# A window of the running mean on VectorE, wide products in the last up stage, and another order inside wide products

## The chip, the cores and the metric

One core of a Trainium2 chip runs the whole program. The metric is the device time of one execution in microseconds (us), the median of several runs.

## What is computed

The program is a five-layer network on 256 positions of width 1024, in float32. Four layers come from the first block (attention of three kinds, then a feed-forward stage of width 2752 with a causal convolution over 3 positions), one from the second block (a mixer, then a feed-forward stage of width 2816). What matters here:

```python
def pool_mixer(u, w_pool, pool_scale):      # u: 512 channels in 4 groups of 128
    for g, w in enumerate((2, 4, 8, 16)):
        mean = (c_g[:, 1:] - lagged) / count        # trailing mean over w positions
        outs.append(mean - uf[:, :, g * 128:(g + 1) * 128])
    mixed = jnp.einsum('bsgc,gcd->bsgd', pooled, w_pool)

def conv_gated_ffn(h, w_up, conv_w, conv_b, w_down):
    u = conv(h @ w_up) + conv_b
    gate, val = jnp.split(u, 2, axis=-1)
    return (silu(gate) * val) @ w_down
```

The second block's feed-forward stage convolves the gate half alone and uses a gelu in place of the silu.

## The kernel before

**Split products.** Every float32 operand of a product is held as two parts in TensorE's float32r form: a high part, which is the value rounded (`w_hi`, `h_hi`, `act_hi`), and a low part, which is what the rounding left (`w_lo`, `h_lo`, `act_lo`). A product is high by high, high by low and low by high. `product` (L1721) issues these as three matmuls of 256 columns for each tile of K (128 rows of the contraction): L1727, L1728, L1729. `wide_product` (L1732) and `wide_outputs` (L1759) use that the high and the low part of the moving operand lie beside each other in `h_both` and `act_both`: for each tile of K one matmul of 256 columns with the low weights (L1737, L1764), then one of 512 columns with the high weights (L1738, L1765). The upper half of the 512-column PSUM bank then holds high by low, and has to be added to the lower half afterwards.

**Where wide products are used.** In the four down stages of the first block all whole tiles of K go wide. In the up stages a chunk is a gate tile and a value tile of 128 outputs each, with 8 tiles of K; `is_wide` (L277) makes chunks 10 to 19 of the 22 (`WIDE_UP`, L73) wide in the first four layers, and none in the second block (`ffn == 4`).

**Weights.** SyncE loads 1 MB chunks into `w_raw` (three buffers), ScalarE rounds each into `w_hi` (L405, five slots), VectorE subtracts for `w_lo` (L943). Both do so between their other steps, at places written out by hand (`split_to`, `ahead`), some chunks ahead of TensorE. The semaphore `lo_ready` counts finished chunks.

**An up stage.** TensorE fills the banks `pj[slot]` and `val_bank[slot]` of chunk j, three slots in turn (RING). `step` on ScalarE (L854) starts the convolution with bias and last tap (L877), splits a weight chunk and applies the activation (L881). `step` on VectorE (L1449) adds the other two taps (L1494), splits a weight chunk, and multiplies gate and value (L1511 in the first block; L1514 in the second, where the value is read from its bank). `split_act` on POOL (L1690) makes the high and low part of the result (L1699, L1702). In a wide chunk ScalarE first copies the banks' upper halves to `tmp` (L865) and VectorE adds the lower halves into `u_sb` (L1486); the taps then read `u_sb`. A bank goes back to TensorE by `bank_free`, counted once per chunk, with the last tap, or in the second block with the product. The down stage begins with 19 of the 22 tiles of K for its first two outputs (`early`, L2334), and needs the last three tiles after that. In the second block the down stage uses `product`.

**The mixer of the second block.** Two chunks hold the four pooling groups; VectorE puts them into `u_sb`. POOL then computes the four windows one after the other (L1640 to L1653): for window w, log2(w) doubling steps, each a small copy (L1644) and an add (L1645), then the first 16 positions by a table of counts (L1648), the rest by 1/w (L1649), minus the token (L1651), and the high and low part (L1652, L1653). Between the windows it issues the DMAs of the bias tables. Beside it the attention over four pairs of heads runs in two groups of two. In each, VectorE takes the scores (`take_scores`), divides (`divide`, L1064 and L1070) and makes low parts (`mix_low`, L1101), ScalarE does the exponentials (L475) and copies, and TensorE fills the time with projections. In the second group (`beside` with `k == 0`, L2047) TensorE waits for all POOL steps before the products of the pooled groups:

```python
pe.wait_ge(pooled, POOL_STEPS)
```

## Time and profile before

| | us |
|---|---|
| median of 3 runs | 1489.89 (1489.51 to 1492.02) |
| profiled execution | 1490.11 |
| its span | 1488.5 |
| TensorE busy | 1480.8 |
| VectorE busy | 1097.1 |
| ScalarE busy | 908.9 |
| POOL busy | 341.9 |

The span is the time from the first to the last instruction in the profiled execution. Matmuls overlap in the records: a 256-column one is shown with about 0.28 us although the next starts 0.12 us later. So the distance from start to start tells how fast TensorE goes, and busy time doesn't. PE is TensorE, DVE is VectorE, ACT is ScalarE; L12 is line 12 of the kernel before.

### The profile page before, as it was taken

Reading aid. Unit: us, or ns where it says so; the run is one execution under the profiler, and the core shown is the slowest. Engines: PE = TensorE matmul, PEld = TensorE weight load, DVE = VectorE, ACT = ScalarE, POOL = GpSimd, SP = SyncE. Lnnn points to the kernel's source line nnn. Section 1 sums busy time; section 2 is a strip of 40 time slices with the busy share of each in tenths; the row PEclk is TensorE's granted clock in tenths of the full one; section 3 lists DMA queues with packets and bytes.
Section 4 is the critical chain, followed back from the end, with each engine's and each line's share of the span. In section 5 each row is a group of like instructions: output and inputs, shape, how many; then the busy total and the mean of one; then the engine's idle time right before and its main releaser. Section 6 shows DMA issues by size and latency. Waiting matters only on the chain.

```text
span 1488.5 us, 27419 instructions
## 1 busy us (share of the span) xinstructions
PE 1480.8 (99%) x10936; PEld 1388.3 (93%) x10936; DVE 1097.1 (74%) x1824; ACT 908.9 (61%) x1487; POOL 341.9 (23%) x474
## 2 busy tenths in 40 slices
PE   9999999999999999999999999999999999999999
PEld 8999988899999888989988899999888989999998
DVE  7778888565588985787899576688995778776545
ACT  7776665456766764576677447766674558544343
POOL 2104222211142222213222221032222381121100
PEclk9999999999999999999999999999999999999999
DMA  7644656443346655552565545446655464365450
GB/s 274 207 160 142 216 193 223 170 166 146 114 142 204 216 201 175 187 180 88 199 223 192 187 170 176 155 145 219 203 198 173 157 216 162 117 227 195 160 214 31
DMA packets 39691, 265.10 MB, mean 178 GB/s; under 512 B 5247, under 2 KB 5562, under 8 KB 8976
## 3 DMA queue, kind: packets, MB, share of 16 engines
q1 hardware_dynamic: 36432, 255.54, 49.6%
q0 software_dynamic: 2992, 7.79, 2.2%
q8 instruction: 86, 1.41, 0.4%
q14 instruction: 37, 0.30, 0.1%
q10 hardware_dynamic: 144, 0.05, 0.0%
HBM read 262.24 MB, written 1.12 MB: 177 GB/s over the span
## 4 chain that ended last, share of the span: by engine, by line
PE 92%; DVE 3%; POOL 3%; ACT 1%; DMA 1%; issue 1%; ACTq 0%; POOLq 0%
PE bank L1727 15%; PE bank L1728 15%; PE bank L1729 15%; PE bank L1738 11%; PE bank L1765 10%; PE bank L1789 6%; PE bank L1737 5%; PE bank L1764 5%; PE bank L1798 3%; DVE w_lo L943 1%; PE bank L1972 1%; DVE tmp L1494 1%; DMA w_raw<-w_std 1%; PE bank L1961 1%; PE bank L1953 1%; PE bank L1952 1%
## 5 line engine op out<-in xcount | busy, mean ns | idle before, releaser
L943 DVE TENSOR_TENSOR w_lo<-w_raw,w_hi 128x2048 fp32r<-128x2048 f32 x239 | 553.4, 2323 | 72.4 <-ACT w_hi L405 72.3
L405 ACT CAST w_hi<-w_raw 128x2048 fp32r<-128x2048 f32 x239 | 452.9, 1904 | 92.2 <-DMA w_raw<-w_std 71.9
L1727 PE MATMUL bank<-h_both,w_hi 128*128 128x256 f32 x1312 | 375.4, 286 | 0.4 <-DVE w_lo L943 0.4
L1728 PE MATMUL bank<-h_both,w_hi 128*128 128x256 f32 x1312 | 371.1, 283 | 0.0
L1729 PE MATMUL bank<-h_both,w_lo 128*128 128x256 f32 x1312 | 371.1, 283 | 0.0
L1727 PEld LDWEIGHTS bank<-h_both,w_hi 128*128 128x128 f32 x1312 | 251.0, 191 | 5.8 <-issue 4.4
L1728 PEld LDWEIGHTS bank<-h_both,w_hi 128*128 128x128 f32 x1312 | 251.1, 191 | 0.3
L1729 PEld LDWEIGHTS bank<-h_both,w_lo 128*128 128x128 f32 x1312 | 251.1, 191 | 0.0
L1738 PE MATMUL bank<-act_both,w_hi 128*128 128x512 f32 x672 | 238.8, 399 | 0.0
L1765 PE MATMUL bank<-h_both,w_hi 128*128 128x512 f32 x640 | 226.3, 399 | 0.0
L1737 PE MATMUL bank<-act_both,w_lo 128*128 128x256 f32 x672 | 188.8, 281 | 0.0
L1764 PE MATMUL bank<-h_both,w_lo 128*128 128x256 f32 x640 | 179.8, 281 | 0.0
L1699 POOL CAST act_both<-tmp 128x256 f32 x110 | 53.7, 488 | 445.5 <-DVE tmp L1511 323.3
L1738 PEld LDWEIGHTS bank<-act_both,w_hi 128*128 128x128 f32 x672 | 126.3, 188 | 30.1
L1727 PE MATMUL bank<-act_both,w_hi 128*128 128x256 f32 x516 | 149.3, 289 | 1.5 <-POOL act_both L1653 1.5
L1765 PEld LDWEIGHTS bank<-h_both,w_hi 128*128 128x128 f32 x640 | 120.3, 188 | 29.8
L1728 PE MATMUL bank<-act_both,w_hi 128*128 128x256 f32 x516 | 145.9, 283 | 0.0
L1729 PE MATMUL bank<-act_both,w_lo 128*128 128x256 f32 x516 | 145.9, 283 | 0.0
L1737 PEld LDWEIGHTS bank<-act_both,w_lo 128*128 128x128 f32 x672 | 127.0, 189 | 0.0
L1764 PEld LDWEIGHTS bank<-h_both,w_lo 128*128 128x128 f32 x640 | 120.9, 189 | 0.0
L1789 PE MATMUL bank<-h_both,w_hi 128*128 128x256 f32 x400 | 106.8, 289 | 0.0
L1789 PE MATMUL bank<-h_both,w_lo 128*128 128x256 f32 x400 | 104.5, 283 | 0.0
(223 smaller groups left out, 2633.3 us busy)
## 6 DMA issues: line engine op xcount, KB each, us to landing
w_raw<-w_std SPq DMA_DIRECT2D x239, 1024.0 KB, 4.9
act_both<-vec_dram POOLq DMA_DIRECT2D x56, 128.0 KB, 3.5
w_raw<-w_std SPq DMA_DIRECT2D x3, 512.0 KB, 8.2
x<-xT SPq DMA_DIRECT2D x2, 512.0 KB, 5.5
out<-x SPq DMA_DIRECT2D x3, 256.0 KB, 2.0
w_raw<-w_std SPq DMA_DIRECT2D x2, 256.0 KB, 4.7
par<-params SPq DMA_DIRECT2D x1, 446.0 KB, 6.4
cst<-consts SPq DMA_DIRECT2D x1, 256.0 KB, 9.2
```

Source lines behind the costliest of these rows:

```text
L405: act.copy(w_hi[:, n % SLOTS, :], w_raw[:, n % RAW, :]).then_inc(hi_ready, 1)
L943: dve.tensor_tensor(w_lo[:, n % SLOTS, :], w_raw[:, n % RAW, :], w_hi[:, n % SLOTS, :].bitcast(F32), ALU.subtract).then_inc(lo_ready, 1)
L1699: pool.tensor_copy(act_hi[:, bass.ds(j, 1), :].squeeze(1) if not isinstance(j, int) else act_hi[rows, j, :], cval[rows, slot, :]).then_inc ...
L1727: pe.matmul(dst, wh, xh, start=first, stop=False, skip_group_check=shared)
L1728: pe.matmul(dst, wh, xl, start=False, stop=False, skip_group_check=shared)
L1729: done = pe.matmul(dst, wl, xh, start=False, stop=last, skip_group_check=shared)
L1737: pe.matmul(bank[:, 0:S], wl, xh, start=start and k == 0, stop=False, skip_group_check=True)
L1738: done = pe.matmul(bank[:, :], wh, pair, start=False, stop=stop and k == len(weights) - 1, skip_group_check=True)
L1764: pe.matmul(bank[:, 0:S], wl, h_hi[:, k, :], start=k == 0, stop=False, skip_group_check=True)
L1765: done = pe.matmul(bank[:, :], wh, h_both[:, k, :, :].rearrange("p a b -> p (a b)"), start=False, stop=k == DT - 1, skip_group_check=True)
L1789: pe.matmul(dst, a, b, start=k == 0 and w is wh and (n == 0 or not shared), stop=False, skip_group_check=shared)
L1798: done = pe.matmul(dst, a, b, start=False, stop=k == DT - 1, skip_group_check=shared)
```

## The change

Four things change.

- The window of 16 leaves POOL. VectorE computes it (`widest_window`) in the first group of heads, between its weight split and the division, with one instruction fewer in the tail (mean minus token in one). ScalarE makes its high part right behind its copy of a head's output, and VectorE the low part (`widest_low`). TensorE waits for `widest_lo` beside the shorter `POOL_STEPS`.
- In the second block's up stage chunks 2 to 21 become wide. Since its products of gate and value read `u_sb` then, the bank goes back with the second add.
- In wide products two tiles of K go together: both matmuls with low weights, then both of 512 columns. `wide_outputs` now calls `wide_product`.
- In wide chunks of all layers the second add signals `bank_free`, where the last tap did; the last tap signals `wide_taps`. POOL waits for `prod_done` in the second block also, for which the one narrow chunk (j = 1) gets a one-column memset.

```diff
-WIDE_UP = range(10, 20)
+WIDE_UP = (range(10, 20),) * 4 + (range(2, FT),)
...
-POOL_STEPS = sum(w.bit_length() - 1 + 4 for w in WINDOWS)
+POOL_STEPS = sum(w.bit_length() - 1 + 4 for w in WINDOWS[:-1])
...
         def is_wide(ffn, j):
 
-            return ffn < 4 and j in WIDE_UP
-
-        def wide_count(ffn, j, v):
-
-            return (ffn * len(WIDE_UP) + j - WIDE_UP[0]) * 2 + v + 1
+            return j in WIDE_UP[ffn]
+
+        def wide_count(ffn, j):
+
+            return sum(len(WIDE_UP[f]) for f in range(ffn)) + j - WIDE_UP[ffn][0] + 1
...
                             if more:
                                 evac_qk(at, slot_of(g0, 0), 0)
                             head_squares(q, d, 0) if da else mix_high(q, t)
+                            if more and not da:
+                                act.wait_ge(widest_sum, WINDOWS[-1].bit_length() + 1)
+                                act.copy(act_hi[:, 16 + len(WINDOWS) - 1, :], acc[:, S:2 * S]).then_inc(widest_hi, 1)
                             if not more:
                                 ahead(c0 + n if da else at - 1, HIGH)
...
                             if wide:
-                                act.wait_ge(halves_added, wide_count(ffn, j, v))
+                                if v == 0:
+                                    act.wait_ge(half_added, wide_count(ffn, j))
+                                else:
+                                    act.wait_ge(bank_free, c + (RING + 1))
                             if raw:
                                 act.wait_ge(first_scaled, first_scaled_count(ffn, 2 * j + v))
                             act.activation(to[:, slot, :], source, ACT.Identity,
...
+                        def widest_window():
+
+                            g, w = len(WINDOWS) - 1, WINDOWS[-1]
+                            src, k, at, done = u_sb[:, g, :], 1, 0, 0
+
+                            def step(ins):
+                                nonlocal done
+                                done += 1
+                                ins.then_inc(widest_sum, 1)
+                                dve.wait_ge(widest_sum, done)
+
+                            while k < w:
+                                dst = acc[:, at * S:at * S + S]
+                                dve.tensor_copy(dst[:, 0:k], src[:, 0:k])
+                                step(dve.tensor_tensor(dst[:, k:S], src[:, k:S], src[:, 0:S - k], ALU.add))
+                                src, k, at = dst, 2 * k, 1 - at
+                            step(dve.tensor_tensor(src[:, 0:16], src[:, 0:16], param("inv_count", 16 * g, 16),
+                                                   ALU.mult))
+                            dve.tensor_tensor(src[:, 0:16], src[:, 0:16], u_sb[:, g, 0:16], ALU.subtract)
+                            dve.scalar_tensor_tensor(src[:, 16:S], src[:, 16:S], 1.0 / w, u_sb[:, g, 16:S],
+                                                     ALU.mult, ALU.subtract).then_inc(widest_sum, 1)
+
+                        def widest_low():
+
+                            g = len(WINDOWS) - 1
+                            dve.wait_ge(widest_hi, 1)
+                            dve.tensor_tensor(act_lo[:, 16 + g, :], acc[:, S:2 * S], act_hi[:, 16 + g, :].bitcast(F32),
+                                              ALU.subtract).then_inc(widest_lo, 1)
...
                             ahead(at - 1)
+                            if more and not da:
+                                widest_window()
                             divide(s + 1, 1, False, b + per, lam_col)
                             if more:
                                 ahead(at)
                             elif da:
                                 ahead(c0 + n)
+                            if more and not da:
+                                widest_low()
                             if not da:
                                 mix_low(q, t)
...
                                     dve.tensor_tensor(u_sb[:, v, :], bank[slot][:, 0:S], u_sb[:, v, :],
-                                                      ALU.add).then_inc(dve_step, 1)
+                                                      ALU.add).then_inc(bank_free if v else dve_step, 1)
...
                         wide = is_wide(ffn, j)
                         if wide:
                             for v, (bank, to) in enumerate(((pj, cgate), (val_bank, cval))):
-                                dve.wait_ge(half_out, wide_count(ffn, j, v))
+                                dve.wait_ge(half_out, wide_count(ffn, j) * 2 - 1 + v)
                                 dve.tensor_tensor(u_sb[:, 2 * (j % 2) + v, :], bank[slot][:, 0:S], to[:, slot, :],
-                                                  ALU.add).then_inc(halves_added, 1)
+                                                  ALU.add).then_inc(bank_free if v else half_added, 1)
...
                         if convs == 2:
                             dve.wait_ge(conv_part, part + 2)
-                            tap(1, 2).then_inc(bank_free, 1)
+                            tap(1, 2).then_inc(wide_taps if wide else bank_free, 1)
                         split()
                         dve.wait_ge(gated, n_ + 1)
                         if convs == 2:
-                            dve.wait_ge(bank_free, c + (RING + 1))
+                            if wide:
+                                dve.wait_ge(wide_taps, wide_count(ffn, j))
+                            else:
+                                dve.wait_ge(bank_free, c + (RING + 1))
                             dve.tensor_tensor(cval[:, slot, :], cgate[:, slot, :], cval[:, slot, :],
                                               ALU.mult).then_inc(prod_done, 1)
                         else:
-                            dve.tensor_tensor(cval[:, slot, :], source(1), cgate[:, slot, :],
-                                              ALU.mult).then_inc(bank_free, 1)
+                            if wide:
+                                dve.wait_ge(bank_free, c + (RING + 1))
+                            product = dve.tensor_tensor(cval[:, slot, :], source(1), cgate[:, slot, :], ALU.mult)
+                            if first or wide:
+                                product.then_inc(prod_done, 1)
+                            else:
+                                product.then_inc(bank_free, 1)
+                                dve.wait_ge(bank_free, c + (RING + 1))
+                                dve.memset(wait_mark[:, 0:1], 0.0).then_inc(prod_done, 1)
...
-                        for g, w in enumerate(WINDOWS):
+                        for g, w in enumerate(WINDOWS[:-1]):
                             src, k, at = u_sb[:, g, :], 1, 0
...
                     def split_act(j, c, slot):
 
                         n_ = j + ffn * FT
-                        if ffn < 4:
-                            pool.wait_ge(prod_done, n_ + 1)
-                        else:
-                            pool.wait_ge(bank_free, c + (RING + 1))
-
+                        pool.wait_ge(prod_done, n_ + 1)
...
-                for k, ((wh, wl), (xh, pair)) in enumerate(zip(weights, moving)):
-                    pe.matmul(bank[:, 0:S], wl, xh, start=start and k == 0, stop=False, skip_group_check=True)
-                    done = pe.matmul(bank[:, :], wh, pair, start=False, stop=stop and k == len(weights) - 1,
-                                     skip_group_check=True)
+                for a in range(0, len(weights), 2):
+                    tiles = range(a, min(a + 2, len(weights)))
+                    for k in tiles:
+                        pe.matmul(bank[:, 0:S], weights[k][1], moving[k][0], start=start and k == 0, stop=False,
+                                  skip_group_check=True)
+                    for k in tiles:
+                        done = pe.matmul(bank[:, :], weights[k][0], moving[k][1], start=False,
+                                         stop=stop and k == len(weights) - 1, skip_group_check=True)
                 return done
...
             def wide_outputs(slot, tile, bank):
 
-
-                for k in range(DT):
-                    wh, wl = w_tile(slot, k, 2 * P, tile * P)
-                    pe.matmul(bank[:, 0:S], wl, h_hi[:, k, :], start=k == 0, stop=False, skip_group_check=True)
-                    done = pe.matmul(bank[:, :], wh, h_both[:, k, :, :].rearrange("p a b -> p (a b)"),
-                                     start=False, stop=k == DT - 1, skip_group_check=True)
+                done = wide_product(bank, [w_tile(slot, k, 2 * P, tile * P) for k in range(DT)],
+                                    [(h_hi[:, k, :], h_both[:, k, :, :].rearrange("p a b -> p (a b)"))
+                                     for k in range(DT)], True, True)
                 return done
...
                             if part == 0:
                                 chunk_ready(at)
                                 pe.wait_ge(pooled, POOL_STEPS)
+                                pe.wait_ge(widest_lo, 1)
```

## Rows read from the trace of the kernel before

**Rows 1.** The page: span, and busy us (share) by engine.
```profile
span 1488.5 us, 27419 instructions
...
PE 1480.8 (99%) x10936; PEld 1388.3 (93%) x10936; DVE 1097.1 (74%) x1824; ACT 908.9 (61%) x1487; POOL 341.9 (23%) x474
```

**Rows 2.** Timeline of TensorE, second block's up stage: start us, us, engine, line.
```profile
1299.92 0.28 PE L1727 MATMUL bank<-h_both,w_hi 128*128 128x256 f32 x1
...
1301.72 0.28 PE L1727 MATMUL bank<-h_both,w_hi 128*128 128x256 f32 x1
```

**Rows 3.** Timeline of TensorE, first wide stretch and what follows.
```profile
182.10 0.28 PE L1764 MATMUL bank<-h_both,w_lo 128*128 128x256 f32 x1
...
182.93 0.40 PE L1765 MATMUL bank<-h_both,w_hi 128*128 128x512 f32 x1
183.17 0.28 PE L1764 MATMUL bank<-h_both,w_lo 128*128 128x256 f32 x1
183.28 0.40 PE L1765 MATMUL bank<-h_both,w_hi 128*128 128x512 f32 x1
183.51 0.28 PE L1764 MATMUL bank<-h_both,w_lo 128*128 128x256 f32 x1
...
238.63 0.28 PE L1727 MATMUL bank<-h_both,w_hi 128*128 128x256 f32 x1
```

**Rows 4.** Windows, second block's up stage: us; PE, PEld, DVE, ACT, POOL busy; clock.
```profile
1288.00:1388.00 100.00, 100.00 (x835) 100.00 (x834) 67.68 (x74) 49.38 (x54) 20.46 (x36) 1.00 0.61 207
```

**Rows 5.** Timeline of TensorE in the pooling stage, at the hole.
```profile
1224.61 0.28 PE L1729 MATMUL bank<-w_hi,h_both 128*128 128x256 f32 x1
1226.44 0.35 PE L1727 MATMUL bank<-act_both,w_hi 128*128 128x256 f32 x1 [1.55 <-POOL act_both L1653]
```

**Rows 6.** Groups by line, first wide stretch: xcount, busy us, mean ns.
```profile
L865 ACT COPY tmp<-bank 128x256 f32<-128x256 f32 x20 | 6.5, 376 | 15.4 <-PE bank L1765 15.4
...
L1486 DVE TENSOR_TENSOR u_sb<-bank,tmp 128x256 f32<-128x256 f32 x20 | 7.6, 419 | 2.6 <-ACT tmp L865 2.6
```

**Rows 7.** Timelines of ScalarE and VectorE, one chunk of the second block's up stage.
```profile
1374.64 0.56 ACT L877 ACTIVATE tmp<-bank,par 128x256 f32<-128x256 f32 x1 [3.09 <-PE bank L1729]
...
1378.36 0.42 DVE L1514 TENSOR_TENSOR tmp<-bank,tmp 128x256 f32<-128x256 f32 x1
```

**Rows 8.** Timeline of POOL at the end of that stage.
```profile
1398.59 0.74 POOL L1702 TENSOR_TENSOR act_both<-tmp,act_both 128x256 fp32r<-128x256 f32 x1
```

**Rows 9.** Timeline of POOL, pooling stage: windows 8 and 16, last rows.
```profile
1211.87 0.73 POOL L1653 TENSOR_TENSOR act_both<-sq,act_both 128x256 fp32r<-128x256 f32 x1
...
1223.65 2.65 POOL L1653 TENSOR_TENSOR act_both<-sq,act_both 128x256 fp32r<-128x256 f32 x1
```

**Rows 10.** Timeline of VectorE in the pooling stage.
```profile
1207.55 2.28 DVE L943 TENSOR_TENSOR w_lo<-w_raw,w_hi 128x2048 fp32r<-128x2048 f32 x1
1212.57 0.18 DVE L1064 RECIPROCAL small<-small 128x4 f32<-128x4 f32 x1 [2.74 <-ACT tmp L475]
1212.79 1.01 DVE L1070 TENSOR_SCALAR tmp<-tmp,small 128x128 f32<-128x128 f32 x4
...
1225.84 1.26 DVE L1070 TENSOR_SCALAR tmp<-tmp,small 128x128 f32<-128x128 f32 x4
```

**Rows 11.** Timeline of TensorE in the pooling stage: transposes.
```profile
1216.46 0.81 PE L1961 MATMUL bank<-cst,tmp 128*128 128x128 f32 x6
...
1228.99 0.82 PE L1961 MATMUL bank<-cst,tmp 128*128 128x128 f32 x6
```

**Rows 12.** The page's part 5, costliest groups: the 512-column matmuls.
```profile
L1738 PE MATMUL bank<-act_both,w_hi 128*128 128x512 f32 x672 | 238.8, 399 | 0.0
L1765 PE MATMUL bank<-h_both,w_hi 128*128 128x512 f32 x640 | 226.3, 399 | 0.0
```

**Rows 13.** Timeline of TensorE, second layer: matmuls of 384 columns.
```profile
406.20 1.56 PE L2139 MATMUL bank<-act_both,tri_r 128*128 128x384 f32 x8
407.60 1.05 PE L2143 MATMUL bank<-tmp,cst 128*128 128x128 f32 x8
```

13 lines of the change are left out of this document (10 added, 3 removed).

## The prediction

> **What bounds the kernel now.** I read the page first. TensorE is busy for 1480.8 of the span's 1488.5 us, and VectorE for 74% [rows 1]. A busy TensorE may still be a slow one, so I went on to the timeline of its matmuls, start to start. In the up stage of the second block a 256-column matmul starts every 0.12 us: fifteen intervals between 1299.92 and 1301.72 [rows 2]. A tile of K costs three of them, 0.360 us. A wide tile of K, one matmul of 256 columns with the low weights and one of 512 with the high ones, takes less: 160 such pairs lie between 182.10 and 238.63, which is 0.3533 us each, in the beat 0.12 then 0.23 to 0.24 [rows 3]. In a stretch of 100 us of that up stage it is busy for all 100, at a granted clock of 1.00, the level of 2.4 GHz [rows 4]. The kernel is bound by how fast TensorE takes matmuls back to back, so a change counts by what it takes out of that stream, and by each hole that it closes or opens. The largest hole that the timeline shows between two matmuls lies in the pooling stage: one starts at 1224.61 and the next at 1226.44, put down to POOL L1653 [rows 5]. In the stream that interval would be 0.12, so the hole is 1.71 us.
>
> The profiled execution took 1490.11 us around its span of 1488.5, 0.22 above the median of 1489.89. I sum against 1490.11 and take 0.22 off at the end. About 0.2%, 3.0 us, is what a measurement of this kernel can tell from no change.
>
> **Part 1, the second block's up stage goes wide.** Chunks 2 to 21 are 20 chunks of two outputs by 8 tiles of K, 320 tiles. Each goes from 0.360 to 0.3533 us, 6.7 ns less: 2.1 us. What it adds lies beside TensorE. Per chunk ScalarE gets two copies out of PSUM at 0.376 and VectorE two adds at 0.419 [rows 6]. In a stretch of 100 us of this stage, 17.4 chunks of 5.76 (48 matmuls by 0.12), VectorE is busy 67.7 and ScalarE 49.4 [rows 4], so 3.9 and 2.8 per chunk. They become 4.7 and 3.6 of the new beat of 5.65 (16 by 0.3533). One link also gets longer: the first copy and the first add come ahead of the bias step, 0.80 us and two hand-overs, say 1.0. From ScalarE's start on a chunk at 1374.64 to the end of VectorE's product at 1378.78 is 4.14 us [rows 7]; it becomes 5.1, still inside 5.65, and three banks give it more room. At the end of the stage the last product's POOL split ends at 1399.33 [rows 8]. The down stage starts about 1391.9 (1374.64 and three chunks of 5.76) and first does 19 tiles for two outputs, 114 matmuls or 13.7 us, so the split has until 1405.6, and 1 us more is covered. The wait and one-column memset for chunk 1 are nothing, behind the same cover. Should the cover go, VectorE would be the bound at its chunk time, and each 0.1 us over 5.65 would cost 2 us over 20 chunks.
>
> **Part 2, the window of 16 moves to VectorE.** POOL ends the window of 8 at 1212.60 and the window of 16 only at 1226.30, its last row stretched to 2.65 us while VectorE runs a w_lo split [rows 9]. Without that window POOL's share is ready 12 us before TensorE comes at 1224.73 (1224.61 plus 0.12).
>
> VectorE does the window between its split from 1207.55 to 1209.83 and the reciprocal at 1212.57, where it idles 2.74 us for ScalarE's exponentials [rows 10]. I bound its instructions by near rows: four adds and the final mean at 0.42 (nearest, [rows 6]), four small copies, one small product and one small subtraction between nothing and the reciprocal's 0.18 [rows 10]: 2.1 to 3.2 us, and I take 3.2 since each step waits for the one before. So the division starts up to 0.5 us late, and the low part adds 0.42. Queued behind them are the split for a chunk several ahead, the low part of a head and the next split; they end at most 1.0 us late. TensorE's transposes of that half start at 1216.46 [rows 11], over 2 us after the division's last row at 1213.80 [rows 10], so 0.5 is covered. ScalarE's added copy, 0.38, delays a w_hi split whose chunk is needed later. The low part of the window is out by about 1217.5, seven microseconds before its reader.
>
> What is late next once the hole is gone? TensorE comes to the transposes of the last group at 1228.99 less 1.71, 1227.28 [rows 11]. The division that they read ends at 1227.10 [rows 10]; with a hand-over that is just about even. So of the 1.71 I count 1.6, with 1.0 and 1.75 as the ends. Moving nothing but an instruction's engine, it adds no DMA; POOL's two bias transfers keep their place.
>
> **Part 3, the order inside wide products.** The order low, high, low, high becomes low, low, high, high, over 672 tiles in the down stages, 640 in the up stages [rows 12] and the 320 new ones: 1632 tiles. No instruction is added or removed; what could change is the time from one start to the next. The trace has no high matmul followed by a high one, so I bound it. The nearest rows are the present intervals themselves: a low one after a low one should behave like the narrow stream, 0.12, and a high one takes 0.233 (0.3533 less 0.12). If an interval belongs to the matmul that runs, the order is worth nothing. If changing width costs something, the saving is bounded by a run of equal 384-column matmuls: eight of them fill the 1.40 us from 406.20 to 407.60, so 0.175 each [rows 13]. A straight line through 0.120 at 256 and 0.175 at 384 gives 0.230 at 512 and 0.350 for the pair, 3.3 ns under the measured one. All of that back would be 5.4 us, half, as half the changes of width go, 2.7. At the very end, the quickest intervals in the beat, 0.23 and 0.11 [rows 3], would give 0.34, some 22 us in all, much of it rounding; at the other, 0.12 and 0.24 give 0.36, 11 us lost. I take nothing, because the same two instructions stand nearest, and keep both ends.
>
> The Trainium skill, TensorE: Matmul & The Clock Gate, section Back-to-back issue gap, gives N/2.4 + 2.5 ns for an isolated warm matmul. By that, estimated, three of 256 columns take 327.5 ns and the wide pair 325.0, so Part 1 would bring 0.8 us and order would bring nothing. The rows stand higher, at 360 and 353.3, and I go by them.
>
> **Part 4, semaphores.** In wide chunks the bank is given back after the second add, and no longer after the last tap. TensorE waits for no bank there, so nothing. The renamed counters add no instruction.
>
> **Sum.** 1490.11 less 2.1, less 1.6, less 0: 1486.4, and against the median 1486.2 us.
>
> **The rivals.**
> Base case, as summed, with order within 1.5 us of nothing: 1484.7 to 1487.8 with the ends of Part 2. Chance 0.50.
> Order gains: alternating widths costs 1 to 8 ns a tile and this comes back. For it speaks the straight line of [rows 13], against it that the wide pair keeps its steady mean in spite of alternating. With the middle value, 2.7 us, 1483.5; with all of 5.4 us, 1480.8. Chance 0.27, of which 0.05 for more than 7.7 us.
> Order loses, the case of the other side: two matmuls of 512 columns in a row each take the slow 0.24 of [rows 3] and two low ones 0.12 each, 0.36 a tile, 6.7 ns more over 1632 tiles, 10.9 us, so 1497.1. It decides from 4.1 ns a tile (6.7 us), where the sum passes 1492.9. For it: narrow matmuls in a row run at a steady 0.12, and some low ones of the pair at 0.11. Against: nothing makes a high one slower for its neighbour. Chance 0.07.
> The hole stays: once POOL is out, another wait stands at the same place, a split or the division, and 0.5 in place of 1.6 us is gained: 1487.3. For it speaks the near tie at 1227.1. Chance 0.08.
> VectorE becomes the bound in Part 1: its chain grows past 5.65 and 20 chunks cost 0.1 us each, cancelling the gain: 1488.3. Against it, [rows 4] leave 0.9 us a chunk. Chance 0.05.
> Wide does not save here, because the second block's banks or data differ: against it, the same instructions and shapes are used. 1488.3, chance 0.03.
>
> **How the numbers follow.** The point is the base case's. The range goes from 1478.5, an order gain of 7.7 us (4.7 ns a tile, past the straight line's 3.3), to 1489.5, an order loss of 3.3 or hardly a gain in Parts 1 and 2; outside stay the larger gains (0.05), the losing order (0.07) and a remnant. Faster by over 0.2% means under 1486.9: two thirds of the base case, nearly all of the gaining one, little else: 0.66. Same 0.27, slower 0.07.
>
> **What would show it.** After the change, the intervals in a wide stretch: two low at 0.12 and two high at 0.233, their sum over four still 0.707; the second block's chunk every 5.65 us; no hole at 1224.6 and POOL ending its windows near 1212.6; VectorE's idle time before the reciprocal filled; TensorE without rows of waiting in the second up stage. Any sum over four that isn't 0.707 makes the prediction wrong by 0.8 us per nanosecond, as there are some 800 such groups. A new hole over 0.5 us between 1210 and 1240 makes Part 2 wrong.

## The result, and the profile of the changed kernel

The changed kernel takes 1477.63 us, median of 5 runs (1477.22 to 1477.95). The kernel before, in five runs beside it, takes 1491.16 (1489.51 to 1492.02). The ratio is 0.9911, with an interval of 0.99 to 0.9922: faster by 0.9%. That is 8.6 us under the predicted 1486.2 and also under the lower end of the range, 1478.5. The profiled execution took 1477.22 around a span of 1475.6, so 12.9 us of span are to be explained. Medians, ranges and ratios in this document are those of executions with a granted clock near 1.00; two ran at a lower one and are left out (one of the kernel before, 1769 us at 0.753, and one of the second kernel below, 2385 us at 0.556, with which its median would be 1486.1).

The page of the changed kernel, parts 1 and 4 (part 4 is the chain that ended last, as shares by engine):

```profile
span 1475.6 us, 26859 instructions
...
PE 1469.5 (100%) x10616; PEld 1366.6 (93%) x10616; DVE 1114.9 (76%) x1877; ACT 922.8 (63%) x1528; POOL 331.5 (22%) x461
...
PE 98%; ACT 1%; DVE 1%; DMA 1%; issue 0%; SPq 0%; ACTq 0%
```

Against [rows 1], TensorE has 320 matmuls fewer, one for each tile of K that went wide. VectorE has 18 us more to do, POOL 10 us less. TensorE is still what bounds the kernel.

The timeline of TensorE in the first wide stretch of the changed kernel (start us, us, engine, line; x2 is a group of two matmuls, so the distance between starts of the groups is what counts):

```profile
181.91 0.40 PE L1791 MATMUL bank<-h_both,w_lo 128*128 128x256 f32 x2
182.15 0.63 PE L1794 MATMUL bank<-h_both,w_hi 128*128 128x512 f32 x2
182.62 0.39 PE L1791 MATMUL bank<-h_both,w_lo 128*128 128x256 f32 x2
182.85 0.62 PE L1794 MATMUL bank<-h_both,w_hi 128*128 128x512 f32 x2
183.31 0.40 PE L1791 MATMUL bank<-h_both,w_lo 128*128 128x256 f32 x2
...
237.65 0.28 PE L1779 MATMUL bank<-h_both,w_hi 128*128 128x256 f32 x1
```

From 181.91 to 237.65 lie 160 tiles: 55.74 us, or 0.3484 each, where [rows 3] had 0.3533. A group of two tiles takes 697 ns and not the 707 that I had forecast. **The order of the matmuls is worth 5.0 ns a tile** in the up stages; in the down stages, where most products have 21 tiles and the last one stands alone, it is 4.5 (353.4 before, 348.9 after). Taken start to start over the whole trace, the four intervals of a group have means of 115.0 (low to low), 116.2 (low to high), 232.9 (high to high) and 233.4 (high to low); in the old order the two were 117 and 236. So it isn't one of the four that got short: each lost some.

The windows view of the changed kernel, first wide stretch and second block's up stage (columns as in [rows 4]):

```profile
182.00:238.00 56.00, 56.00 (x324) 48.89 (x323) 51.22 (x80) 38.27 (x60) 11.45 (x20) 1.00 0.58 198
1270.00:1370.00 100.00, 100.00 (x576) 87.25 (x576) 83.21 (x114) 65.43 (x96) 21.66 (x38) 1.00 0.57 196
```

In the last up stage VectorE rises from 67.7 to 83.2 of 100 us, 4.64 a chunk of 5.57 (16 by 0.3484), close to the 4.7 worked out ahead. TensorE has no idle time in it. In the first wide stretch VectorE stands at 51.2 of 56, so there it has 4.8 us left in ten chunks. This number comes back in the last experiments.

The timeline of VectorE in the pooling stage of the changed kernel:

```profile
1202.48 0.14 DVE L1277 COPY acc<-u_sb 128x1 f32<-128x1 f32 x1
...
1203.64 0.59 DVE L1277 COPY acc<-acc 128x4 f32<-128x4 f32 x1
...
1205.19 0.59 DVE L1280 TENSOR_TENSOR acc<-acc,par 128x16 f32<-128x16 f32 x1
...
1205.91 0.41 DVE L1283 SCALAR_TENSOR_TENSOR acc<-acc,u_sb 128x240 f32<-128x240 f32 x1
1206.23 0.17 DVE L1074 RECIPROCAL small<-small 128x4 f32<-128x4 f32 x1
```

And of POOL and of TensorE, same stage:

```profile
1204.90 0.85 POOL L1709 TENSOR_TENSOR act_both<-sq,act_both 128x256 fp32r<-128x256 f32 x1
```

```profile
1217.32 0.28 PE L1781 MATMUL bank<-w_hi,h_both 128*128 128x256 f32 x1
1217.44 0.28 PE L1779 MATMUL bank<-act_both,w_hi 128*128 128x256 f32 x1
```

POOL is done at 1205.75 and TensorE comes at 1217.44, 0.12 after the matmul before it: the interval of 1.83 us in [rows 5] is gone. The window takes VectorE 3.75 us, from 1202.48 to 1206.23, where I had taken 3.2; a copy of 4 columns stands with 0.59 and a product of 16 with 0.59, over the bound of 0.18 that I had set for small ones, and the first of its adds (not shown) with 0.54 in place of 0.42. The time is there all the same: the old wait of 2.74 us ahead of the reciprocal is filled, and the later division holds nothing up.

The span's 12.9 us add up so: order, of the tiles that were wide before 640 by 5.0 ns and 672 by 4.5, 6.2; the second block's up stage, 320 tiles from 0.360 to 0.3484, 3.7; the hole, 1.7; together 11.6. Of the other 1.3, two holes of 0.35 in the up stages of layers 2 and 3 before have no counterpart after, which is 0.7, and the first wide tile starts 0.2 earlier (181.91 against 182.10). The last 0.4 I can't place. One of them in the timeline of the kernel before:

```profile
465.47 0.28 PE L1729 MATMUL bank<-h_both,w_lo 128*128 128x256 f32 x1
465.94 0.38 PE L1727 MATMUL bank<-h_both,w_hi 128*128 128x256 f32 x1 [0.19 <-DVE w_lo L943]
```

TensorE waits there for a low part whose weight chunk came late. The size of this hole isn't the kernel's alone: it is 0 in the profile of the changed kernel, 1.07 and 1.49 in the profiles of two experiments below.

### The profile page after: what moved, and what is told of

Its sections match the earlier page's. It is cut to its first block, busy times and chain, and to the rows that moved or that the text cites. A ratio compares the mean times of both kernels' runs of the same rounds, so it can differ in the third digit from the quotient of the medians.

```text
span 1475.6 us, 26859 instructions
## 1 busy us (share of the span) xinstructions
PE 1469.5 (100%) x10616; PEld 1366.6 (93%) x10616; DVE 1114.9 (76%) x1877; ACT 922.8 (63%) x1528; POOL 331.5 (22%) x461
## 4 chain that ended last, share of the span: by engine, by line
PE 98%; ACT 1%; DVE 1%; DMA 1%; issue 0%; SPq 0%; ACTq 0%
PE bank L1794 26%; PE bank L1779 15%; PE bank L1780 14%; PE bank L1781 14%; PE bank L1791 13%; PE bank L1842 6%; PE bank L1851 3%; PE bank L2025 1%; PE bank L2014 1%; PE bank L2006 1%; PE bank L2005 1%; PE bank L2379 1%; PE bank L2026 1%; DMA w_raw<-w_std 1%; PE bank L2078 0%; PE bank L2193 0%
## 5 line engine op out<-in xcount | busy, mean ns | idle before, releaser
L1794 PE MATMUL bank<-h_both,w_hi 128*128 128x512 f32 x960 | 301.5, 395 | 0.0
L1779 PE MATMUL bank<-h_both,w_hi 128*128 128x256 f32 x992 | 284.6, 287 | 0.0
L1780 PE MATMUL bank<-h_both,w_hi 128*128 128x256 f32 x992 | 280.6, 283 | 0.0
L1781 PE MATMUL bank<-h_both,w_lo 128*128 128x256 f32 x992 | 280.5, 283 | 0.0
L1794 PE MATMUL bank<-act_both,w_hi 128*128 128x512 f32 x672 | 212.0, 395 | 0.0
L1779 PEld LDWEIGHTS bank<-h_both,w_hi 128*128 128x128 f32 x992 | 189.9, 191 | 5.0 <-issue 4.2
L1780 PEld LDWEIGHTS bank<-h_both,w_hi 128*128 128x128 f32 x992 | 190.0, 192 | 0.3
L1791 PE MATMUL bank<-h_both,w_lo 128*128 128x256 f32 x960 | 188.6, 278 | 0.0
L1794 PEld LDWEIGHTS bank<-h_both,w_hi 128*128 128x128 f32 x960 | 146.1, 189 | 0.0
L1781 PE MATMUL bank<-act_both,w_lo 128*128 128x256 f32 x516 | 145.9, 283 | 0.0
L1791 PE MATMUL bank<-act_both,w_lo 128*128 128x256 f32 x672 | 135.2, 279 | 0.0
L1540 DVE SCALAR_TENSOR_TENSOR tmp<-u_sb,par,tmp 128x255 f32<-128x255 f32 x234 | 113.2, 524 | 21.7 <-ACT tmp L887 20.9
L1842 PE MATMUL bank<-h_both,w_hi 128*128 128x256 f32 x400 | 106.7, 288 | 0.3 <-DVE w_lo L1139 0.2
L1794 PEld LDWEIGHTS bank<-act_both,w_hi 128*128 128x128 f32 x672 | 103.7, 189 | 1.5
```

Source lines behind the costliest of these rows:

```text
L1540: return dve.scalar_tensor_tensor(to[:, slot, lag:S], source(v)[:, 0:S - lag], par[:, bass.ds(at + (4 * v + 2 - lag), 1)], to[:, slot, lag:S],
L1779: pe.matmul(dst, wh, xh, start=first, stop=False, skip_group_check=shared)
L1780: pe.matmul(dst, wh, xl, start=False, stop=False, skip_group_check=shared)
L1781: done = pe.matmul(dst, wl, xh, start=False, stop=last, skip_group_check=shared)
L1791: pe.matmul(bank[:, 0:S], weights[k][1], moving[k][0], start=start and k == 0, stop=False, skip_group_check=True)
L1794: done = pe.matmul(bank[:, :], weights[k][0], moving[k][1], start=False, stop=stop and k == len(weights) - 1, skip_group_check=True)
```

## The experiments

Each kernel but the first is the changed one with one edit. Where no ratio is given, the kernel ran once, and its trace is what it was run for.

### Taking the change apart

**The order alone.** The kernel before, with the grouping by two tiles and nothing else:

```diff
-                for k, ((wh, wl), (xh, pair)) in enumerate(zip(weights, moving)):
...
+                for a in range(0, len(weights), 2):
+                    tiles = range(a, min(a + 2, len(weights)))
...
```

> The kernel before with one part of the change alone, the order inside wide products: low, low, high, high for two tiles of K. In the changed kernel a group of four takes 697 ns from start to start where two pairs took 707, so 5.0 ns a tile. Theory A (the order itself makes the wide stream faster): 1312 wide tiles by 5.0 ns, 6.5 us less than before, some 1484. Rival B (the gain comes from something else in the change, and the shorter intervals need it): within 1 us of before.

Measured: 1483.71 us (1483.11 to 1485.96), 0.9955 times the kernel before (0.9937 to 0.9973). Its timeline of TensorE:

```profile
190.51 0.40 PE L1739 MATMUL bank<-h_both,w_lo 128*128 128x256 f32 x2
...
191.21 0.39 PE L1739 MATMUL bank<-h_both,w_lo 128*128 128x256 f32 x2
```

A group of two every 0.70 us, as in the changed kernel. The span fell by 7.0 to 1481.5. The wide tiles have 6.2 of it, as above, and the two holes of 0.35, which this profile doesn't have, 0.7. With nothing else changed, the order gains.

**All but the order.** The changed kernel with the order of before:

```diff
-                for a in range(0, len(weights), 2):
-                    tiles = range(a, min(a + 2, len(weights)))
+                for a in range(0, len(weights), 1):
+                    tiles = range(a, min(a + 1, len(weights)))
```

> The changed kernel with the old order back, low, high, low, high, in all wide products. Theory A: 1632 wide tiles by 5.0 ns, 8.1 us slower than the changed kernel, some 1485.8, which is my forecast of 1486.2 for the change without an order gain. Rival B: 1478, as the changed kernel.

Measured: 1485.8 us (1485.17 to 1487.93), ratio 0.9966 (0.9954 to 0.9979).

```profile
190.18 0.28 PE L1791 MATMUL bank<-h_both,w_lo 128*128 128x256 f32 x1
...
191.24 0.28 PE L1791 MATMUL bank<-h_both,w_lo 128*128 128x256 f32 x1
```

Three tiles take 1.06 us, 0.353 each: the old beat is back, and with it 8.2 us against the changed kernel. Its wide tiles account for 7.8, 960 in the up stages by 5.0 ns and 672 in the down stages by 4.5. This kernel is my sum without its third part, and it lands within 0.4 of the 1486.2 I had predicted for the whole.

**The last up stage narrow.**

```diff
-WIDE_UP = (range(10, 20),) * 4 + (range(2, FT),)
+WIDE_UP = (range(10, 20),) * 4 + (range(0),)
```

> The changed kernel with no wide chunks in the second block's up stage (its 20 chunks narrow again). By the intervals of the changed kernel a chunk there takes 16 by 348.3 ns, 5.57 us, and narrow 48 by 120, 5.76: 3.7 us slower than the changed kernel, some 1481.4. Were the wide chunks worth only what I forecast for them in the old order, 2.1 us, it would be 1479.7.

Measured: 1481.59 us (1481.36 to 1481.77), ratio 0.9932 (0.9915 to 0.9949). Its span of 1479.7 is 4.1 over the changed kernel's, against 3.7 worked out; 0.3 of that stands before the first 512-column matmul, where the two kernels are alike. Part 1 is worth 3.7 in this kernel, 2.1 of it for going wide in the old order and 1.6 for the new one.

**The window back on POOL.**

```diff
-                        for g, w in enumerate(WINDOWS[:-1]):
+                        for g, w in enumerate(WINDOWS):
...
-                                widest_window()
...
-                                widest_low()
...
-                                pe.wait_ge(widest_lo, 1)
```

> The changed kernel with the window of 16 back on POOL. The hole of 1.7 us opens again before the pooled products: 1479.3. Rival (the window's place is worth nothing, the time comes from elsewhere): 1477.6, without a hole.

Measured: 1480.93 us (1480.04 to 1482.1), ratio 0.9925 (0.9909 to 0.9942), 3.3 over the changed kernel, where 1.7 was due. Its timeline of TensorE shows what is the window's and what isn't:

```profile
465.12 0.28 PE L1774 MATMUL bank<-h_both,w_lo 128*128 128x256 f32 x1
466.31 0.39 PE L1772 MATMUL bank<-h_both,w_hi 128*128 128x256 f32 x1 [0.92 <-DVE w_lo L950]
...
1220.05 0.28 PE L1774 MATMUL bank<-w_hi,h_both 128*128 128x256 f32 x1
1221.89 0.36 PE L1772 MATMUL bank<-act_both,w_hi 128*128 128x256 f32 x1 [1.55 <-POOL act_both L1702]
```

The hole of the kernel before stands again at its place, 1.72 us over the beat, released by POOL. The hole at 465, 1.07 over the beat, waits for a weight chunk, 750 us before the pooling stage: it can't come from the window. And the first 512-column matmul starts at 183.56 here and at 182.15 in the changed kernel: 1.4 us are gone before any line that the edit touches. So the hole that Part 2 closes is 1.7; what this profile shows beyond it stands in places that the edit doesn't touch, and of the 3.3 between the medians the rest isn't shown to be the window's.

### How long should the groups be?

If what is paid is a change of width, longer groups should gain more. The same loop with 4, 99 (all tiles of a product) and 3 in place of 2:

> The changed kernel with groups of four tiles of K: four low matmuls, then four of 512 columns. Theory C (each change of width costs 5 ns, since one change a tile fewer brought 5.0): changes go from one a tile to a half, 2.5 ns a tile less, 345.9 ns, so 4.1 us under the changed kernel, some 1473.5. Rival D (all that is wrong with the old order is a high matmul between two low ones, and two in a row already have everything): 348.3 ns a tile still, 1477.6. Rival E (three or more narrow matmuls in a row fall back to the 120 ns of the narrow stream, where two take 115): low ones at 118 to 120, 351 ns a tile, 1482.

> The changed kernel with all tiles of a product in one group: eight low matmuls then eight high ones in the up stages, 19 or 21 in the down stages. Theory C: a quarter of a change a tile in the up stages and about a tenth in the down stages, 344.7 and 343.9 ns, so 6 to 7 us under the changed kernel, some 1471. Rival D: 1477.6. Rival E: low matmuls at 120 ns each as in the narrow stream, high ones at 233: 353 ns, so 1485.

> The changed kernel with groups of three. By the traces so far a group costs 6.7 ns above 346.7 a tile where it is one tile, 3.4 for two, 16.6 for four and 20 for eight or more. Theory K (two is a special fit, and from three on a group already pays the cost of a long run): 10 to 16 ns a group, 350 to 352 ns a tile, 1480 to 1483. Rival C again (a change of width costs and fewer are better): under 1477.6.

Measured: by four 1482.15 us (1481.58 to 1483.53), ratio 0.9943 (0.9925 to 0.996); the whole product 1478.2 (1477.31 to 1479.8), 0.9917 (0.9899 to 0.9934); by three 1478.69 (1478.27 to 1479.23), 0.9924 (0.9907 to 0.9941). Timelines of TensorE, by four:

```profile
189.94 0.63 PE L1791 MATMUL bank<-h_both,w_lo 128*128 128x256 f32 x4
190.41 1.09 PE L1794 MATMUL bank<-h_both,w_hi 128*128 128x512 f32 x4
191.34 0.64 PE L1791 MATMUL bank<-h_both,w_lo 128*128 128x256 f32 x4
```

and with whole products, in a down stage:

```profile
264.15 4.95 PE L1794 MATMUL bank<-act_both,w_hi 128*128 128x512 f32 x21
268.94 0.28 PE L2379 MATMUL bank<-act_both,w_hi 128*128 128x256 f32 x1
...
269.17 2.68 PE L1791 MATMUL bank<-act_both,w_lo 128*128 128x256 f32 x21
271.69 2.00 PE L1794 MATMUL bank<-act_both,w_hi 128*128 128x512 f32 x8
```

By four a group takes 1.40 us, 0.3508 a tile (mean over the trace). In the long runs the beat becomes steady: 21 low ones from 269.17 to 271.69, 0.120 each, and 21 high ones from 264.15 to 268.94, 0.228 each; past the first few, each high interval is 226.7 ns. So a tile without any change of width costs 120.0 + 226.7 = 346.7 ns. What the measured kernels take, per tile, over all wide products of their traces (8 tiles each in the up stages, so that threes are 3, 3 and 2; mostly 21 in the down stages):

| tiles in a group | 1 | 2 | 3 | 4 | 8 | 19 or 21 |
|---|---|---|---|---|---|---|
| ns a tile, up stages | 353.3 | 348.4 | 348.5 | 350.9 | 349.2 | |
| ns a tile, down stages | 353.4 | 348.9 | 350.2 | 350.7 | | 348.0 |
| over 346.7 | 6.6, 6.7 | 1.7, 2.2 | 1.8, 3.5 | 4.2, 4.0 | 2.5 | 1.3 |

A change of width does cost something, but not a fixed price for each: then two would leave half of what one leaves, four a quarter. Two leaves a quarter to a third, and four is worse than two. My expectation for three, 350 to 352 ns a tile and 1480 to 1483 us, was met in the down stages alone; in the up stages three stands next to two, and so does the time. After a change the intervals are uneven for a few matmuls (low ones of 113 to 120, high ones of 227 to 236), and what a group costs depends on where it is cut.

**Long groups in the down stages only.** In the down stages, by the table, groups of 19 or 21 beat groups of two by 0.9 ns, over 672 tiles 0.6 us. (The 347.6 ns of the expectation, worked out with 20 ns a group, is 0.4 low.)

```diff
-                            wide_product(bank, weights[0:whole], hidden, a == 0, False)
+                            wide_product(bank, weights[0:whole], hidden, a == 0, False, FT)
```

> The changed kernel with groups of two in the up stages and whole products in the down stages, where a group of 21 costs its 20 ns only once: 347.6 ns a tile against 348.3, over 672 tiles 0.5 us, so 1477.1. If the long runs cost something elsewhere, above 1477.6.

Measured: 1478.34 us (1477.87 to 1479.14), ratio 0.9922 (0.9905 to 0.9938): no gain that can be told from the changed kernel. In its trace the down stages do have their 348.0, 0.6 us less in all. But its profile has the hole in the second layer's up stage again, larger than all that was to be won:

```profile
463.79 0.28 PE L1781 MATMUL bank<-h_both,w_lo 128*128 128x256 f32 x1
465.40 0.39 PE L1779 MATMUL bank<-h_both,w_hi 128*128 128x256 f32 x1 [1.33 <-DVE w_lo L953]
```

### What does the order act on?

Three things change between two neighbours in the old order: the width, the columns of the bank that are written, and the place in the bank's sequence of sums. Two kernels vary the second and the third. In the first, the pairs of the old order have the low matmul write the bank's upper half; in the second, the gate's and the value's bank alternate, both low ones, then both high ones, so that no bank has two alike in a row.

```diff
-                        pe.matmul(bank[:, 0:S], weights[k][1], moving[k][0], start=start and k == 0, stop=False,
+                        pe.matmul(bank[:, S:2 * S], weights[k][1], moving[k][0], start=start and k == 0, stop=False,
```

```diff
+                                for dst, (wh, wl) in tiles:
+                                    pe.matmul(dst[:, 0:S], wl, h_hi[:, k_, :], start=k_ == 0, stop=False,
...
+                                for dst, (wh, wl) in tiles:
+                                    done = pe.matmul(dst[:, :], wh, h_both[:, k_, :, :].rearrange("p a b -> p (a b)"),
```

> The changed kernel in the old order, with the low matmul added into the upper half of the bank instead of the lower (both halves are added up later, so the sum is the same). Theory F (the sequence of widths alone sets the intervals): 353.3 ns a tile as in the old order, 1486. Rival G (the low matmul and the high one meet in the same columns of the bank, and the distance between those accumulations costs): another interval, under 350 or over 356 ns.

> The changed kernel with the wide up chunks in another grouping of two: the same tile of K for both outputs, low, low into two banks, then high, high into two banks. Same sequence of widths, other banks and the same moving operand twice. Theory F: 348.3 ns a tile, 1477.6. Rival G (what helps is two matmuls into the same bank or with moving operands that differ): back near 353 ns in the up stages, 960 tiles by 5 ns, 1482.4.

Measured, in one run each: the first 1487.12 us with 353.4 ns a tile, the second 1479.09 us with the intervals of the changed kernel. Timelines of TensorE, of the first and of the second:

```profile
190.27 0.28 PE L1791 MATMUL bank<-h_both,w_lo 128*128 128x256 f32 x1
190.38 0.40 PE L1794 MATMUL bank<-h_both,w_hi 128*128 128x512 f32 x1
...
191.33 0.28 PE L1791 MATMUL bank<-h_both,w_lo 128*128 128x256 f32 x1
```

```profile
189.89 0.40 PE L2341 MATMUL bank<-h_both,w_lo 128*128 128x256 f32 x2
...
190.59 0.39 PE L2341 MATMUL bank<-h_both,w_lo 128*128 128x256 f32 x2
```

Three pairs in 1.06 and a group in 0.70: neither the columns nor the bank matter. What is left is the sequence of widths, or that of the weights, low part and high part.

To part these, the sequence of the weights was kept or grouped, and the widths made equal: the low matmul also 512 wide in groups of two, and, in the narrow products, the three terms each for two tiles in turn.

```diff
-                        pe.matmul(bank[:, 0:S], weights[k][1], moving[k][0], start=start and k == 0, stop=False,
+                        pe.matmul(bank[:, :], weights[k][1], moving[k][1], start=start and k == 0, stop=False,
```

```diff
-                for k, ((wh, wl), (xh, xl)) in enumerate(zip(weights, moving)):
...
+                for a in range(0, len(pairs), 2):
+                    tiles = range(a, min(a + 2, len(pairs)))
...
```

> The changed kernel with the low matmul at 512 columns too (it then also adds low by low, a term that the kernel leaves out). No width changes at all inside a wide product. Theory H (a matmul costs N at 2.4 GHz and 13.3 ns, and every run of equal widths reaches that, as the long runs of the ungrouped kernel did with 120 and 226.7 ns): all intervals 226.7 ns, 453.3 a tile, 171 us over 1632 tiles above the changed kernel, some 1649. Rival I (the 226.7 needs rest after a run of short ones; a stream of long ones alone stays at the 233 of the groups of two): 466 ns a tile, some 1670.

> The changed kernel with the same grouping by two in the narrow products (high by high twice, high by low twice, low by high twice; all 256 columns). Theory H: 120 ns as before, 1477.6. Rival J (grouping helps by itself, whatever the widths, through the order of the weights): under 120 ns, and 3 ns on some 4500 matmuls would be 13 us.

Measured: 1651.7 us with mean intervals of 226.8 to 227.1 ns inside the groups, and 1477.41 us with the narrow beat still 120 ns. The timeline of TensorE with all of 512 columns:

```profile
299.86 0.62 PE L1794 MATMUL bank<-act_both,w_hi 128*128 128x512 f32 x2
...
301.67 0.62 PE L1794 MATMUL bank<-act_both,w_hi 128*128 128x512 f32 x2
```

Eight matmuls in 1.81 us. At 256 columns the order of the terms is worth nothing. At 512 only the order by two was run, but there is no slow 233 in it. So it is the sequence of widths that sets the intervals.

**Another pair of widths.** Low matmuls of 384 columns beside high ones of 512, in pairs and by two:

```diff
-                        pe.matmul(bank[:, 0:S], weights[k][1], moving[k][0], start=start and k == 0, stop=False,
+                        pe.matmul(bank[:, 0:S + P], weights[k][1], moving[k][1][:, 0:S + P], start=start and k == 0, stop=False,
```

> The changed kernel in the old order, with the low matmul at 384 columns instead of 256 (it adds part of low by low, which the kernel leaves out). At N over 2.4 GHz and 13.3 ns a matmul, 384 and 512 columns take 173.3 and 226.7, 400.0 ns a tile. Theory L (what the old order lost is a cost of going between widths, more for a larger step): half the step, so 2 to 5 ns above 400. Theory M (it comes from 256-column matmuls, which at 120 ns stand at a limit that longer ones don't reach): 400.0 ns. Total 1562 and up to 8 more.

> The same in groups of two. Theory L: 0.5 to 2 ns above 400 a tile. Theory M: 400.0, the same as the pairs. Total about 1562.

Measured, in one run each: 1576.07 us with 408.3 ns a tile, and 1583.05 with 413.0, means over the trace. Timelines of TensorE, pairs, then by two:

```profile
199.91 0.34 PE L1791 MATMUL bank<-h_both,w_lo 128*128 128x384 f32 x1
200.09 0.39 PE L1794 MATMUL bank<-h_both,w_hi 128*128 128x512 f32 x1
...
201.13 0.34 PE L1791 MATMUL bank<-h_both,w_lo 128*128 128x384 f32 x1
```

```profile
199.85 0.52 PE L1791 MATMUL bank<-h_both,w_lo 128*128 128x384 f32 x2
...
202.33 0.52 PE L1791 MATMUL bank<-h_both,w_lo 128*128 128x384 f32 x2
```

Neither theory named these numbers. Three pairs take 1.22 in this up stage, six tiles by two 2.48; the up stages have 406.7 and 413.3 a tile, the down stages 410.6 and 412.7. Of one width the two would take some 400 to 402, an estimate: 226.7 for the high one, and for 384 columns 173.3 by a line through 120.0 and 226.7, or the 175 of [rows 13]. So pairs lose 6 to 8 and twos 11 to 13: **here the order of the change costs time**, 4.7 ns a tile. That a group of two gains is a fact about 256 beside 512, and no rule. What in TensorE makes the uneven intervals stays open.

### Can more chunks go wide?

With 11.6 ns a tile to be had, the other chunks of the first block's up stages are tempting: four more per layer are 256 tiles, 3.0 us. Against that stands VectorE's 51.2 of 56.

```diff
-WIDE_UP = (range(10, 20),) * 4 + (range(2, FT),)
+WIDE_UP = (range(6, 20),) * 4 + (range(2, FT),)
```

The second kernel has `range(8, 20)` there, two chunks more per layer.

> The changed kernel with chunks 6 to 19 wide in the first four layers' up stages, where 10 to 19 are. 16 more chunks by 0.187 us (16 tiles by 360 less 348.3 ns), 3.0 us less than the changed kernel, 1474.6, if VectorE keeps up: in a wide stretch of those stages it is busy nine tenths of the time and has two adds more per chunk. Rival: VectorE falls behind after ten chunks or so, TensorE waits for banks or weights, and it is slower than 1477.6.

> The same with chunks 8 to 19: 8 more wide chunks, 1.5 us less, 1476.1, if VectorE keeps up; slower than 1477.6 if not.

Measured: from chunk 6 on 1491.38 us (1489.54 to 1494.91), ratio 1.0008 (0.9999 to 1.0018): the whole gain of the change is lost. From chunk 8 on 1476.97 (1476.17 to 1481.75), ratio 0.9918 (0.9899 to 0.9936). The windows of the first, at the first layer's wide stretch and at its end, then its timelines of TensorE and of VectorE there:

```profile
180.00:238.00 58.00, 58.00 (x336) 50.63 (x335) 54.59 (x84) 39.51 (x64) 11.39 (x20) 1.00 0.57 195
240.00:252.00 12.00, 10.00 (x69) 9.44 (x68) 11.66 (x19) 9.40 (x13) 2.28 (x4) 0.88 0.61 209
```

```profile
246.88 0.28 PE L1781 MATMUL bank<-h_both,w_lo 128*128 128x256 f32 x1
249.16 0.77 PE L1791 MATMUL bank<-act_both,w_lo 128*128 128x256 f32 x2 [2.00 <-issue]
249.73 1.05 PE L1794 MATMUL bank<-act_both,w_hi 128*128 128x512 f32 x2
250.58 0.41 PE L1791 MATMUL bank<-act_both,w_lo 128*128 128x256 f32 x1
```

```profile
246.78 2.28 DVE L953 TENSOR_TENSOR w_lo<-w_raw,w_hi 128x2048 fp32r<-128x2048 f32 x1
```

VectorE is busy for 11.66 of 12 us, its low part of a weight chunk ends at 249.06, and 0.1 later TensorE goes on, at the turn to the down stage, after 2.28 us without a start. The other three layers have the like, 2.5, 3.3 and 3.6 us. Each hole costs twice: behind it two matmuls of 512 columns take 0.85 us, 0.425 each in place of 0.233, with the granted clock at 0.88 in that window where it was 1.00, which is a stretch at the level of 1.2 GHz. All four holes end 0.10 us after the end of such a low part, and `down` waits there for `lo_ready`. VectorE is the next bound, as the rival had it.

Its busy share in the wide stretch, 54.6 of 58 us, would not have told. By the times at which its low parts end, it lost its lead: in the changed kernel they are 4.1 us apart from 175.1 to 187.4, and some 5.6 after that, with the wide chunks; with chunks from 6 on wide they are 5.5 apart from 177.7 on already.

Since two more chunks seemed to gain a little, that kernel and the changed one ran once more side by side.

> The changed kernel as it is, beside the next one on the same chip, so that half a microsecond can be judged: 1477.6.

> Chunks 8 to 19 wide in the first four layers. Eight chunks at 0.187 us would bring 1.5 us; the first measurement gave 1477.0 where 1476.1 was expected. Theory: TensorE's stream is shorter by 1.5 us and a hole elsewhere takes a part back, so 1476 to 1477, under the changed kernel. Rival: no difference beyond the scatter of either.

Measured: the changed kernel 1478.36 us (1477.47 to 1480.77), ratio 0.9916 (0.9902 to 0.993); wide from chunk 8 on 1476.29 (1475.78 to 1480.85), ratio 0.9895 (0.988 to 0.991). The median is 2.1 us lower beside it, where 128 tiles by 11.6 ns are 1.5. In both kernels single runs lie 2 to 5 us above the median, and the two intervals overlap a little; in the first comparison the ratios were 0.9918 and, for the changed kernel in its own batch, 0.9911. The traces help: counted from the first tile in which the kernels differ, the first profile with chunks from 8 on is 1.2 us shorter than the changed kernel's, and no hole stands in its wide stretches. And the long run of 1480.85, which was profiled, has its loss in front of all that:

```profile
32.31 0.28 PE L1781 MATMUL bank<-h_both,w_lo 128*128 128x256 f32 x1
34.95 0.36 PE L1779 MATMUL bank<-h_both,w_hi 128*128 128x256 f32 x1 [2.35 <-DVE h_both L1178]
```

VectorE had waited 2.4 us there for a transfer into `act_both`. So this kernel beats the kernel before, by 1.05%, and is probably, not surely, 1 to 2 us better than the changed kernel. It is the best version found.

## Why the prediction was wrong

**The third part failed, and it put the number out.** The step was "I take nothing, because the same two instructions stand nearest", resting on "if an interval belongs to the matmul that runs, the order is worth nothing". An interval doesn't belong to the matmul that runs: the same 512-column matmul starts its successor after 236 ns in pairs, 233 by two, 226.7 in a run of its own. Order brought 5.0 ns on each of 960 tiles and 4.5 on each of 672, 7.8 us; 1486.2 less 7.8 is 1478.4, against 1477.63 measured. The other 0.8 is about the two holes of 0.35 that the kernel before had in its profile and the changed one hadn't; no part of the prediction speaks of them, and how large they are is a matter of the single execution.

The trace of before had the answer in part. The straight line through 0.120 and 0.175 [rows 13] says 0.230 for 512 columns and 0.350 for the tile; measured in a run of equal widths it is 0.2267 and 0.3467. I knew that the pair stood 3.3 ns over the line, priced it as a rival at 2.7 to 5.4 us, and gave it 0.27. What made me prefer nothing was that the pair's mean is steady, and a steady mean says nothing on what it is made of: in the old order every matmul had a neighbour of the other width, so no row could show what alternation costs. The line was the only evidence from outside that order, and it should have been the likeliest case. Read off 1.40 us for eight matmuls it was too coarse, though, to see that the pair stands 6.6 and not 3.3 ns over a stream of one width. And the range stopped at an order gain of 7.7 us, 0.1 short of the 7.8, although the quickest intervals of [rows 3] put the bound at 22.

The Trainium skill, TensorE: Matmul & The Clock Gate, section Back-to-back issue gap, gives N/2.4 + 2.5 ns for an isolated warm matmul, 109.2 for 256 columns and 215.8 for 512. This kernel's stream doesn't agree: in runs of equal width the intervals are 120.0 and 226.7, which N/2.4 + 13.3 fits. The slope agrees with the runs, the constant doesn't.

**Part 1 held.** In the kernel with the old order the tiles of the second block's up stage take 353.3 ns, so the 2.1 us for 6.7 ns on 320 tiles is borne out, and that kernel came to 1485.8. VectorE went to 4.64 us a chunk (4.7 forecast), ScalarE from 2.8 to 3.65 (3.6 forecast), and TensorE waited for neither. That a chunk takes 5.57 and not 5.65 is the third part again. The last products and POOL's splits stayed under the cover of the down stage's first 19 tiles.

**Part 2 held.** The hole of 1.71 went, 1.6 had been taken. The window was 3.75 us long and not 3.2, because three of its small instructions took 0.59, 0.59 and 0.25, over the reciprocal's 0.18, and one add 0.54. With a near tie at the last group's transposes I had 1.0 as the lower end; no wait showed there.

**Part 4 held**: no wait for a bank in any wide chunk.

**The rivals.** "Order gains" was right in kind, and with 7.8 us fell just into its outer part, beyond 7.7, to which I had given 0.05. "Order loses", "the hole stays", "VectorE becomes the bound" and "wide does not save" did not happen here. But VectorE does become the bound with four more wide chunks a layer, and "order loses" is what happens with 384 beside 512 columns.

**What would show it** worked: the sum over a group of four stood first on that list, at 0.707, with 0.8 us for each nanosecond off. It came out at 0.697, ten off, and 8 us went with it.

## What to carry to other kernels

When TensorE is the bound and matmuls of two widths alternate, measure the distance from start to start in a run of each width alone, and compare the mixed stream's sum with it: the difference is what an order can give back, and which order gives it has to be tried, since two in a row gained 5 ns here and lost 5 with other widths. Price an untried order by the rows of equal neighbours and not by the rows of the mix itself. And before work is moved to an engine with 91% of a stretch used up, look at the lead that it builds ahead of the stretch and would lose: four chunks more per layer cost 14 us where two cost nothing.

## What the runs showed of the hardware that I had not expected

- The distance between matmuls depends on the widths of the neighbours beyond the next one: in a long run the first high intervals are 233.3, 235.8, 228.3, 232.6 and 230.8 ns, and only then a steady 226.7. The extra per tile is not monotone in the length of the groups: in the up stages 6.6, 1.7, 1.8, 4.2 and 2.5 ns for 1, 2, 3, 4 and 8.
- With 384 beside 512 columns, grouping by two is slower than alternating: 413.0 against 408.3 ns, in one run each.
- Four columns can take VectorE longer than 252: the window's copy of 4 columns stands with 0.59 us, the add of 252 behind it with 0.41, while POOL worked beside it.
- After a hole of 2.28 us, matmuls came at the level of 1.2 GHz (0.425 us for 512 columns), while the hole of 1.83 us in the pooling stage was followed by none: the granted clock from 1225 to 1232 in the kernel before was 1.00. The length of the hole alone doesn't decide it: after the one of 2.63 us at 32.31, in the run of 1480.85, the clock from 32 to 40 was 1.00 too.
- The hole in the second layer's up stage, which waits for a late weight chunk, was 0.35, 0, 1.07 and 1.49 us in four kernels that are alike in that stage but for the order in its wide products. And up to the first 512-column matmul, where the changed kernel and the one with the window on POOL are alike, their profiles differ by 1.4 us (182.15 and 183.56). So single runs carry a microsecond or more of such waits, and differences of 1 us between these kernels need more than one run.
